# A fifth expert weight slot, uniform expert steps and the gate applied at the expert output

## The edit

- Five weight slots in place of four. The fifth lies over the routing's scratch tables and is first loaded once the plan is done; `SLOTS = 5`, and slots are chosen modulo five. The plan holds a code for each half-tile (slot, turn and the expert's parity) instead of the expert's number.
- All engines run step 0 and then a loop over all other steps; no other step is unrolled.
- The combining weight and the gate are applied where VectorE takes the rows out of PSUM, in place of ScalarE's plain copy. The plan therefore also places each row's weight (`hsel[:, 1]`, `wmap`). In the final stage the two rows of a token are added, and only the sample rows are multiplied by their gate. Six pairs of buffers in place of three.
- At the start, the first eight chunks of the modulation's weights have a buffer each and are issued one after another. The bias and gain loads go to GpSimd's queue, the lambda computation to a later place.

```diff
+LANES = 2
+LW = P // LANES
-SLOTS = 4
+SLOTS = 5
+CODE_MAX = 65 * (NE - 1) + 3 * ((NE - 1) // SLOTS)
...
         def expert_steps(eng, step, mid):
-            step(0, 0, 2)
-            step(1, 1, 2)
+            step(0, False)
             with eng.Fori(0, mid) as m:
-                step(m + 2, 2, 2)
-            step(mid + 2, 2, 1)
-            step(mid + 3, 2, 0)
+                step(m + 1, True)
...
-        def in_slots(eng, ea, eb, body):
-            for hi in range(2):
-                with eng.If((((ea >> 1) + (1 - hi)) & 1) > 0):
-                    for lo in range(2):
-                        with eng.If(((ea + (1 - lo)) & 1) > 0):
-                            for far in range(2):
-                                with eng.If(((eb - ea + (1 - far)) & 1) > 0):
-                                    sa = 2 * hi + lo
-                                    body(sa, (sa + far) % SLOTS)
+        def in_slots(eng, codes, body):
+            def lanes(k, slots, turns):
+                if k == LANES:
+                    body(slots, turns)
+                    return
+                for far in range(2):
+                    with eng.If((((codes[k] >> 6) - (codes[k - 1] >> 6) + (1 - far)) & 1) > 0):
+                        at_ = slots[-1] + far
+                        lanes(k + 1, slots + (at_ % SLOTS,), turns + (turns[-1] + at_ // SLOTS,))
+            first = codes[0]
+            with eng.If(((first >> 2) & 1) > 0):
+                lanes(1, (4,), (0,))
+            with eng.If((((first >> 2) + 1) & 1) > 0):
+                for hi in range(2):
+                    with eng.If((((first >> 1) + (1 - hi)) & 1) > 0):
+                        for lo in range(2):
+                            with eng.If(((first + (1 - lo)) & 1) > 0):
+                                lanes(1, (2 * hi + lo,), (0,))
...
-            for m in range(2, 6):
+            for m in range(DC):
                 load_ada(m)
...
-            for m in range(6, DC):
-                sp.wait_ge(W["ada_use"], m - 5)
-                load_ada(m)
...
-            load_gate_up(SLOTS - 1)
-            load_down(SLOTS - 1)
-            sp.wait_ge(W["plan_done"], 1)
+            load_gate_up(3)
+            load_down(3)
+            sp.wait_ge(W["plan_done"], 2)
+            load_gate_up(4)
+            load_down(4)
...
             for n in range(2 * NT):
...
-                TS(hsel[n % 4][:, :], C("iota")[:, 0:TCOLS], R["hi"][:, n:n + 1], C("tokid")[:, n:n + 1],
+                TS(hsel[n % 4][:, 1, :], C("iota")[:, 0:TCOLS], R["hi"][:, n:n + 1], cw[:, n % 2, n // 2:n // 2 + 1],
+                   ALU.is_equal, ALU.mult)
+                TS(hsel[n % 4][:, 0, :], C("iota")[:, 0:TCOLS], R["hi"][:, n:n + 1], C("tokid")[:, n:n + 1],
                    ALU.is_equal, ALU.mult).then_inc(S["sel_done"], 1)
...
+            def weighted_rows(j, stored):
+                nc.vector.tensor_copy(wab[:, :], wmap[:, :, bass.ds(j, 1)].rearrange("p k n -> p (k n)")).then_inc(S["gmul_done"], 1)
+                dve.wait_ge(W["gmul_done"], 2 * j + 1)
+                TS(gmul[:, :], gate_fp[:, :], wab[:, 0:1], wab[:, 1:2], ALU.mult, ALU.add).then_inc(S["gmul_done"], 1)
+                dve.wait_ge(W["gmul_done"], 2 * j + 2)
+                dve.wait_ge(W["y_ps"], j + 1)
+                if stored:
+                    dve.wait_ge(W["y_out"], 16 * j)
+                TT(yrow[:, :], psum[:, 5:7, :].rearrange("p b n -> p (b n)"), gmul[:, :], ALU.mult).then_inc(S["y_done"], 1)
...
             for t in range(NT):
                 n = rows(t)
-                dve.wait_ge(W["scaled_done"], t + 1)
-                y0, y1 = yg[t % 3][0][0:n, :], yg[t % 3][1][0:n, :]
-                link(STT(y0, y1, cw[0:n, 1, t:t + 1], y0, ALU.mult, ALU.add))
-                link(TT(y0, y0, mod_row(t, (gate_fp, gate_fs)), ALU.mult))
+                dve.wait_ge(W[f"yg_in{t % 3}"], 32 * (t // 3 + 1))
+                y0, y1 = yg[t % NYG][0][0:n, :], yg[t % NYG][1][0:n, :]
+                TT(y0, y0, y1, ALU.add).then_inc(S["comb_done"], 1)
+                dve.wait_ge(W["comb_done"], 2 * t + 1)
+                if t == NT - 1:
+                    link(TT(y0, y0, gate_fs[0:n, :], ALU.mult))
                 TT(x1[0:n, t, :], x1[0:n, t, :], y0, ALU.add).then_inc(S["comb_done"], 1)
                 if t >= 1:
                     finish(t - 1)
```

More of the change, by code:

```diff
@@ L34 @@
 FC = FE // P
-HT = P // 2
-MAXS = (2 * TOK // HT + NE + 1) // 2
+LANES = 2
+LW = P // LANES
+MAXS = (2 * TOK // LW + NE + LANES - 1) // LANES
 TCOLS = MAXS + 2
-HCOLS = 2 * MAXS + 2
-SLOTS = 4
+HCOLS = LANES * MAXS + LANES
+SLOTS = 5
+CODE_MAX = 65 * (NE - 1) + 3 * ((NE - 1) // SLOTS)
 def expert_at(k):
@@ L165, in build @@
         shift_s = at("shift_s", O_AB + 8 * K, [P, D]); scale_s = at("scale_s", O_AB + 12 * K, [P, D])
-        wada = [at(f"wada{i}", O_VKQ + 8 * K * i, [P, 4, 512]) for i in range(6)]
+        wada = [at(f"wada{i}", o, [P, 4, 512]) for i, o in enumerate([O_VKQ + 8 * K * k for k in range(6)] + [O_H, O_H + 8 * K])]
         cond = at("cond", O_MA, [NSEQ + 1, D]); cth = at("cth", O_MA + 4 * K, [NSEQ + 1, D])
-        lamv = at("lamv", O_MA + 8 * K, [P, 4, HD]); gsub = small[:, 96:224]
+        lamv = at("lamv", O_X + 29 * K, [P, 4, HD]); gsub = small[:, 96:224]
         mod = at("mod", O_X + 20 * K, [P, 3, 512]); lng = at("lng", O_X + 26 * K, [P, 512])
@@ L239, in build @@
         O_R = O_VKQ + 15 * K
-        rt = at("rt", O_R, [P, 3300])
+        rt = at("rt", O_R, [P, 3400])
         lsel = [at(f"lsel{i}", O_MA + 4 * K + 512 * i, [P, P]) for i in range(4)]
-        hsel = [at(f"hsel{i}", O_MA + 6 * K + 256 * i, [P, TCOLS]) for i in range(4)]
+        hsel = [at(f"hsel{i}", O_MA + 6 * K + 512 * i, [P, 2, TCOLS]) for i in range(4)]
         xrow = at("xrow", O_MA, [P, TCOLS], I32)
@@ L247, in build @@
         vmap = at("vmap", O_MA + 8 * K, [P, 3, TCOLS])
-        WSLOT = (O_W, O_W + 24 * K, O_W + 72 * K, O_W + 48 * K)
+        wmap = at("wmap", O_MA + 11 * K, [P, 2, TCOLS])
+        wab = at("wab", O_MA + 1152, [P, 2])
+        gmul = at("gmul", O_MA + 4 * K, [P, D])
+        WSLOT = (O_W, O_W + 24 * K, O_W + 72 * K, O_W + 48 * K, O_W + 96 * K)
         wgu = [at(f"wgu{i}", o, [P, 2, DC, FE]) for i, o in enumerate(WSLOT)]
@@ L254, in build @@
         sidx = at("sidx", O_MA + 1088, [P, 1], I32)
[L255 to L260, removed]
+        xg = at("xg", O_R + 24 * K, [P, D])
+        xT = at("xT", O_R + 28 * K, [P, DC, P])
+        th = at("th", O_R + 32 * K, [P, FE])
+        gated = at("gated", O_MA + 2 * K, [P, FE])
+        hid = at("hid", O_MA + 3 * K, [P, FE])
+        hidT = at("hidT", O_MA + 9 * K, [P, FC, P])
         yrow = at("yrow", O_MA + 12 * K, [P, D])
@@ L264, in build @@
         lnfin = at("lnfin", O_AB + 8 * K, [P, D])
-        yg = [[at(f"yg{i}_{k}", O_W + 8 * K * i + 4 * K * k, [P, D]) for k in range(2)] for i in range(3)]
-        fin = [at(f"fin{i}", O_W + 24 * K + 4 * K * i, [P, D]) for i in range(2)]
-        fjunk = at("fjunk", O_W + 32 * K, [P, D])
+        NYG = 6
+        yg = [[at(f"yg{i}_{k}", O_W + 8 * K * i + 4 * K * k, [P, D]) for k in range(2)] for i in range(NYG)]
+        fin = [at(f"fin{i}", O_W + 48 * K + 4 * K * i, [P, D]) for i in range(2)]
+        fjunk = at("fjunk", O_W + 56 * K, [P, D])
         ssq, rstd = small[:, 0:9], small[:, 9:18]
@@ L286, in build @@
                         ("ws", NT), ("cnt", NE), ("nt", NE), ("inca", NE), ("incb", NE), ("first", NE), ("slot", 2 * NT),
-                        ("lo", 2 * NT), ("hi", 2 * NT), ("pcol", 1)):
+                        ("lo", 2 * NT), ("hi", 2 * NT), ("pcol", 1), ("wcode", NE)):
             R[name] = rt[:, off:off + n]
             off += n
-        assert off <= 3300
+        assert off <= 3400
         INC, MID = HCOLS, HCOLS + NE
@@ L304, in build @@
         qz_done s_ps mask_done nmax_done exp_done adiff_done adT_ps adT_sb o_ps ssqh_done rstdh_done att_done attT_ps attT_sb
[L305 to L308, removed]
+        dscore_ps kseq_in0 kseq_in1 kseq_in2 vseq_in0 vseq_in1 kp_ps kp_sb0 kp_sb1 qbd_done ds_ps dnew_done dmax_done dexp_done pair_done
+        da_ps da_sb do_ps osb_done pick_ps ssqs_done rstds_done atts_done         wout_in lead_done rest_done half_used rows_in mix_ps x1_done ssq2_done rstd2_done h2_done h2_out0 h2_out1 h2T_ps h2T_sb lg_ps lg_done
+        rexp_in rexp_done tcols_done oh_done sel_done map_ps plan_done
+        wgu_in0 wgu_in1 wgu_in2 wgu_in3 wgu_in4 wdn_in0 wdn_in1 wdn_in2 wdn_in3 wdn_in4 gidx_done sidx_done xg_in go_on
         xgT_ps xT_sb gu_ps th_done hid_done hidT_ps hidT_sb y_ps y_done y_out
-        yg_in0 yg_in1 yg_in2 comb_done scaled_done ssq3_done rstd3_done fin_done fin_out0 fin_out1
-        dve_step act_step pool_step m_dve_step""".split()
+        yg_in0 yg_in1 yg_in2 comb_done gmul_done ssq3_done rstd3_done fin_done fin_out0 fin_out1
+        dve_step pool_step m_dve_step""".split()
         S = {n: sem(n) for n in names}
@@ L387, in load_x @@
```

(170 more changed lines are left out.)

55 lines of the change are left out of this document (15 added, 40 removed).

## What the kernel has to compute

```python
mod = (silu(c) @ w_ada + b_ada)          # 1024 x 6144, gives shift, scale and gate of both parts
...
h2 = rmsnorm(x, ln_ffn) * (1 + sc_f) + sh_f
grp_prob = softmax(t @ w_rg + b_rg); g_p, g_idx = top_k(grp_prob, 1)
e_val, e_idx = top_k(logits of that group's 8 experts, 2)
e_w = softmax(e_val) * g_p
for e in range(32):
    hid = silu(t @ w_gate[e]) * (t @ w_up[e])
    out += combine[:, e:e+1] * (hid @ w_down[e])
x = x + g_f * out
y = rmsnorm(x, ln_final)
```

## Where the time went without the edit

| what | value |
|---|---|
| median of three runs | 1300.9 us |
| the profiled execution: time / span | 1294.72 / 1292.9 us |
| TensorE busy | 1066.4 us (82%) |
| VectorE busy | 460.6 us (36%) |
| ScalarE busy | 322.1 us (25%) |
| GpSimd busy | 187.6 us (15%) |
| mean granted TensorE clock | 0.912 |
| 0 to 50 us: TensorE busy, DMA share, GB/s | 20.51 us, 0.94, 327 |
| 900 to 940 us: the same | 37.85 us, 0.68, 259 |
| 1000 to 1100 us: the same | 91.36 us, 0.95, 376 |
| 1240 to 1293 us: VectorE busy, DMA share, GB/s | 43.79 us, 0.63, 225 |

### Profiler output for the unedited kernel

The page is one execution under the profiler, slowest core; times in us unless marked ns, Lnnn a source line. Parts: engine busy times, 40 slices in busy tenths (PEclk is TensorE's granted clock), DMA queues, the critical chain, the costliest instruction groups (busy, mean ns, idle before and its releaser), DMA issues.

```text
span 1292.9 us, 16676 instructions
## 1 busy us (share of the span) xinstructions
PE 1066.4 (82%) x5599; PEld 676.9 (52%) x5600; DVE 460.6 (36%) x943; ACT 322.1 (25%) x612; POOL 187.6 (15%) x314
## 2 busy tenths in 40 slices
PE   3699999999987899778889998368999998999700
PEld 0365778899984565545447886323433333334200
DVE  1543353233337877434344453800000000000058
ACT  1422121101115565423331221001222221212133
POOL 0112000100001221003310111011111211112024
PEclk9699999999998999888958999568999999999965
DMA  8798101111102212099743103825669999984065
GB/s 284 281 335 317 54 1 49 37 33 50 49 6 66 66 47 58 8 314 326 253 126 132 49 33 124 339 90 217 252 251 393 350 374 399 414 347 147 36 214 189
DMA packets 70012, 229.86 MB, mean 178 GB/s; under 512 B 12716, under 2 KB 25388, under 8 KB 54578
## 3 DMA queue, kind: packets, MB, share of 16 engines
q1 hardware_dynamic: 53922, 185.84, 39.0%
q0 software_dynamic: 16016, 43.00, 9.5%
HBM read 212.50 MB, written 27.32 MB: 185 GB/s over the span
## 4 chain that ended last, share of the span: by engine, by line
PE 70%; DVE 9%; DMA 7%; issue 7%; ACT 4%; SPq 1%; POOL 1%; POOLq 0%; ACTq 0%; DVEq 0%
PE psum L925 15%; PE psum L563 7%; PE psum L909 7%; DMA wada<-in_w_ada_dram 4%; PE psum L685 4%; PE psum L686 4%; PE psum L687 4%; PE psum L621 4%; PE psum L623 3%; PE psum L622 3%; PE psum L706 2%; PE psum L893 2%; PE psum L760 2%; PE psum L715 2%; ACT pexp L1068 2%
## 5 line engine op out<-in xcount | busy, mean ns | idle before, releaser
L925 PE MATMUL psum<-wgu,xT 128*64 128x512 f32 x864 | 200.7, 618 | 26.1 <-issue 22.9
L925 PEld LDWEIGHTS psum<-wgu,xT 128*64 128x64 f32 x864 | 67.9, 142 | 140.4 <-issue 137.0
L1666 DVE SCALAR_TENSOR_TENSOR gated<-th,psum 128x256 f32<-128x256 f32 x27 | 11.4, 421 | 354.8 <-ACT th L1204 354.8
L909 PE MATMUL psum<-wdn,hidT 128*64 128x512 f32 x216 | 98.3, 598 | 15.1 <-issue 15.0
L910 PE MATMUL psum<-wdn,hidT 128*64 128x512 f32 x216 | 98.4, 598 | 0.0
L685 PE MATMUL psum<-hTH,wcvH 128*128 128x352 f32 x288 | 93.9, 326 | 2.1 <-DVE wcvL L1307 2.1
L686 PE MATMUL psum<-hTH,wcvL 128*128 128x352 f32 x288 | 93.0, 323 | 0.0
L687 PE MATMUL psum<-hTL,wcvH 128*128 128x352 f32 x288 | 92.9, 323 | 0.0
L621 PE MATMUL psum<-wH,hTH 128*128 128x512 f32 (+1 forms) x216 | 88.2, 408 | 2.4 <-DVE hTL L1296 2.4
L706 PE MATMUL psum<-kT,qz 128*128 128x512 f32 (+3 forms) x192 | 77.6, 519 | 14.9 <-ACT pexp L1068 13.3
L623 PE MATMUL psum<-wH,hTL 128*128 128x512 f32 (+1 forms) x216 | 85.9, 398 | 0.0
(11 more groups left out here) (279 smaller groups left out, 1757.6 us busy)
## 6 DMA issues: line engine op xcount, KB each, us to landing
wgu<-in_w_gate_dram SPq DMA_DIRECT2D x32, 1024.0 KB, 10.0
wgu<-in_w_up_dram SPq DMA_DIRECT2D x32, 1024.0 KB, 12.2
wdn<-in_w_down_dram SPq DMA_DIRECT2D x32, 1024.0 KB, 11.3
wada<-in_w_ada_dram SPq DMA_DIRECT2D x24, 1024.0 KB, 7.5
kseq<-in_cache_k_dram SPq DMA_DIRECT2D x64, 256.0 KB, 3.5
vseq<-in_cache_v_dram POOLq DMA_DIRECT2D x64, 256.0 KB, 3.5
yg<-y_scratch SPq DMA_DIRECT2D x16, 512.0 KB, 5.0
wcv<-in_w_in_dram SPq DMA_DIRECT2D x12, 512.0 KB, 3.8
```

The costliest lines, as they stand in the source:

```text
L909: mm(psum[0:HT, 5 + n, :], hidT[:, c, 0:HT], wdn[sa][:, c, a], start=(c == 0), stop=(c == FC - 1))
L925: last = mm(psum[lo:lo + HT, 2, :].rearrange("p (g n) -> p g n", g=2), xT[:, c, lo:lo + HT], wgu[s][:, :, c, :], start=(c == 0), stop=(c = ...
```

## A guess before measuring

Arrival of conditioning weights was taken to bound the start, TensorE the expert stage, a VectorE chain the final stage. Terms: -4 + 4.5 - 8 - 4 + 3 - 10 = -18.5 us, hence about 1282 us, range 1270 to 1293 us.

## On the chip

Slower: a run takes 2.1% more time than it did.

The changed kernel took 1323.62 us (median of 4 runs, 1321.64 to 1326.24) against 1298.33 us for the kernel before, run beside it: a ratio of 1.0209, with a 95% interval of 1.018 to 1.0237. It is slower by about 25 us, where 18.5 us less were forecast.

A forecast was written before the change was run, and what follows sets the result against it.

The forecast's parts named there:

- The larger choice of slots: Expert stage: one more branching level and some arithmetic, twice in each of 27 steps, adds 3 us.
- other side: Strongest case against the forecast: the larger branch tree costs half a microsecond at each of 54 choices, 27 us, time about 1306 us.
- The unrolled steps' disappearance: Expert stage: second and last two unrolled steps join the loop, removing entry gaps (2.31, 4.39 us) and slow products; 8 us off.
- The start: Start, waiting 31.74 us for conditioning weights: eight chunks issued together, bias and gain loads moved to GpSimd; 4 us off, by estimate.
- Planning: Before the expert steps: a third selector tile on VectorE at 0.22 us adds 4 us, a few planning operations 0.5 us.
- The fifth slot: Expert stage: loads get one expert more of lead, against a 2.9 us weight wait and slow products after it; 4 us off.
- The final stage: Final VectorE chain: gate multiply leaves, ScalarE scaling ahead of the first tile too; about 3.9 us a tile against 4.9, 10 us off.

## Afterwards

### Why the prediction was wrong

The forecast was 1282 us, 18.5 us less; the kernel took 1323.62 us, 25 us more. **The main cause is the choice of weight slots on TensorE.** The five-slot choice puts 5 to 8 tests (conditions, taken one after another) ahead of most copies of the products, where the four-slot choice put 3 to 6, and TensorE stands idle while its program goes through them. Its idle time without a visible releaser grew by 27.5 us in the expert stage (37.9 to 65.4 us). With the choice alone rewritten into if and else arms, at most 4 tests deep, the changed kernel took 1292.35 us. With two more tests alone added to the kernel before, that took 1335.8 us, 40 us more than the 1295.61 us that it took beside it. With the fifth slot alone undone, it took 1285.31 us.

Term by term, as the forecast summed them:

- *The larger choice of slots adds 3 us.* This is the step that failed: the gaps grew by 27.5 us. Its basis was about 1 us of gap in 13 places, taken as a level that one more condition would raise a little. The gap is no level: it is near zero behind 2 or 3 tests and 2.32 us in the mean behind 8, ahead of the gate and up products. Slots 0 to 3 moved to the long end; only slot 4, asked first, has no gap. The forecast's own other side, half a microsecond at each of 54 choices, 27 us, was the right mechanism and the right size; the forecast gave a slower kernel a chance of 0.05.
- *That other side gave 1306 us, and 1323.62 came.* In the profiled execution three more amounts account for most of the rest, told in the next points: 8 us of the unrolled steps that did not come, 4 us of the start that do not show there, and 4 us of the first gather that were left out. 1306 + 8 + 4 + 4 = 1322 us.
- *The unrolled steps' disappearance takes 8 us off.* It gave nothing. The gap of 4.4 us and the slow products of the last step went, but the gaps ahead of the first two gate and up products grew from 2.3 and 2.6 to 3.6 and 4.2 us, those of the early down products from 1.1 to 2.3 us, and a gap of 2.3 us ahead of the hidden transposes is new. These gaps stand where the steps' code is entered first, and there is always a first step; what makes them so long was not tried.
- *The start gains 4 us.* About right, though the trace of the changed kernel hides it. There the first input products start 7.6 us sooner (45.4 us instead of 53.0). The later chunks still share two buffers, and TensorE's products waited 6.3 us for them, in five waits, where it had been 2.5 us in two; 3.5 us were left at the end of these chunks (122.8 for 126.2 us). The rest went in the decode attention: it took 125.8 us instead of 122.8, at a mean granted clock of 0.81 for 0.85, and the output projection starts at 672.9 for 673.4 us. That loss is not the change's doing. The kernel before with two more tests, whose code up to there is the old one, took 127.2 us for the decode attention (0.80); the changed kernel with if and else arms and a late first load of the fifth slot took 122.4 us (0.83). In the four kept traces with the changed start the chunks end at 118.1 to 123.6 us, in the two with the old one at 124.6 and 126.2 us: 4.1 us sooner in the mean.
- *Planning adds 4.5 us.* Right: 3.6 us from the first counting product to the last placing product (21.3 to 24.9 us). Left out was that the fifth slot's first load runs beside the first gather of rows, which took 8.41 us for 4.21. With if and else arms and that load held back until the gather had landed, the gather took 4.33 us instead of 8.89 with the arms alone, and the kernel 5.0 us less, of which the traces show about 2 us on the way to the first expert products. In the changed kernel the gather's 4.2 us are the third amount.
- *The fifth slot takes off 4 us of waiting for weights.* Right in kind: the 2.9 us of waiting are gone, and with four slots in the otherwise changed kernel 3.4 us of it return. It is small beside its price.
- *The final stage is 10 us shorter.* Right: 62.0 to 52.6 us from the last down product to the end, and in the way forecast: tile follows tile in 3.8 us in the mean, where it was 4.9 us, and VectorE waits 0.44 us for GpSimd's small operations at every second tile.

The other parts of the change together do shorten the kernel: without the fifth slot it was 1.1% faster than the kernel before (ratio 0.9892, interval 0.983 to 0.9955). Whether the fifth slot with short choices and a late first load (0.9927, 0.9899 to 0.9955) is worse or better than no fifth slot isn't settled; the intervals overlap.

### What to carry to other kernels

Before a run-time choice among copies gets one more level, count the conditions that the engine passes on the way to each copy, and set them against the gaps that the trace already shows ahead of the same work. A gap that differs from step to step with the path taken is a price per condition, which a mean hides. Conditions written as an if and its else ask once; a row of opposite conditions asks again for each arm. With the row rewritten so, and nothing else, the changed kernel went from 1323.62 to 1292.35 us.

### What the runs showed of the hardware

In steps 4 to 24 of the changed kernel the gap was at most 0.04 us up to 3 tests; further down, each test cost about half a microsecond ahead of the gate and up products (1.33 us at 6 tests, 2.32 us at 8). Over gate and up and down products together it was less: two tests more at each of 54 choices took the gaps from 37.9 to 66.6 us, 0.27 us a test. The Trainium skill, page "Advanced Engine Details and Errata", section "Control Flow Timing", gives about 108 ns for a compare-and-branch. By the rows here a test costs 2.5 to nearly 5 times that figure; in these kernels it also has register instructions in front, so the two need not price the same thing.

The Trainium skill, page "Runtime: NRT & Kernel Launch", section "Instruction fetch mechanics", says that a taken branch out of the fetched window has to wait for code to be loaded. In the loop the trace of the changed kernel does not show that: of the instruction queues the view of DMA queues lists for the changed kernel, from 900 to 1260 us (queue, kind: packets, MB, share), one packet:

```profile
q14 instruction: 1, 0.01, 0.0%
```

From 845 to 900 us, where the steps' code is entered first, eight packets moved on the main instruction queue:

```profile
q8 instruction: 8, 0.13, 0.9%
```

The kernel before had eight there too, and the changed kernel with if and else arms, whose first gaps were 8.5 us, had seven. Code loading may bear on the long gaps of the first steps, but no run isolated them, and the packets do not tell why they grew.

A third point is the clock. The decode attention, whose code is the same in both kernels, ran its first 77 us at a granted clock of 0.82 to 0.83 in the changed kernel where it had 0.87 to 0.91 (windows: stretch, length, busy time and instructions of TensorE, weight loads, VectorE, ScalarE, GpSimd, then granted clock, DMA share, GB/s). Before:

```profile
543.20:580.00 36.80, 29.20 (x200) 17.85 (x200) 14.21 (x34) 10.93 (x22) 1.44 (x3) 0.87 0.79 263
580.00:620.00 40.00, 35.72 (x274) 21.49 (x272) 15.96 (x45) 14.22 (x29) 13.49 (x26) 0.91 0.94 330
```

After:

```profile
539.70:576.50 36.80, 29.38 (x196) 18.80 (x196) 13.52 (x33) 10.55 (x22) 1.19 (x2) 0.82 0.76 262
576.50:616.50 40.00, 36.88 (x268) 22.66 (x266) 16.55 (x45) 13.07 (x27) 13.37 (x25) 0.83 0.88 310
```

In the rest of it the clock was 0.79 for 0.77. The change is not the reason: with two tests added to the kernel before, whose code up to there is unchanged, these 77 us ran at 0.82 and 0.83 too, and with if and else arms and the late load in the changed kernel at 0.83 and 0.91. So one profiled execution against another can differ by 3 to 5 us in this stage alone (122.4 to 127.2 us in six traces); what lowered the clock was not tried.
